# Last feed-forward stage: high and low parts of the input in one 512-column product

**Profile.** One profiled execution on the slowest core, in us unless ns is written; L12 is line 12 of the kernel. 1 busy time (PEld: TensorE's weight loads), 2 busy tenths in 40 slices (PEclk: granted clock), 3 DMA queues, 4 the chain that ended last, 5 costly groups with the idle time before them and its releaser, 6 DMA issues.

```text
span 2210.8 us, 29923 instructions
## 1 busy us (share of the span) xinstructions
PE 2194.7 (99%) x12317; PEld 1914.9 (87%) x12317; DVE 1391.8 (63%) x1924; ACT 919.2 (42%) x1388; POOL 209.3 (9%) x313
## 2 busy tenths in 40 slices
PE   8999999999999999999999999999999999999999
PEld 7888888888888888888888898888889899999997
DVE  6988822677666565586762277665237868677754
ACT  4322212567644454332222153222126766555442
POOL 0000000000432340000000000000000034330000
PEclk9999999999999999999999999999999999999999
DMA  9776522221212222355543236565332243346864
GB/s 327 213 234 189 182 95 96 78 77 41 94 59 78 84 68 79 112 172 171 174 150 110 98 111 196 179 185 170 109 97 82 64 130 115 115 133 188 243 186 157
DMA packets 300385, 300.86 MB, mean 136 GB/s; under 512 B 9648, under 2 KB 267288, under 8 KB 300248
## 3 DMA queue, kind: packets, MB, share of 16 engines
q1 hardware_dynamic: 299648, 298.69, 43.6%
q10 hardware_dynamic: 600, 0.25, 0.0%
HBM read 297.86 MB, written 1.05 MB: 135 GB/s over the span
## 4 chain that ended last, share of the span: by engine, by line
PE 91%; DVE 4%; ACT 2%; DMA 1%; issue 1%; POOL 0%; SPq 0%; ACTq 0%; DVEq 0%
PE PS L1952 14%; PE PS L1953 14%; PE PS L1958 14%; PE PS L1938 6%; PE PS L1940 6%; PE PS L1939 6%; PE PS L1972 5%; PE PS L1977 5%; PE PS L1973 5%; PE PS L2518 2%; PE PS L2595 1%; PE PS L2096 1%; PE PS L2092 1%; PE PS L2091 1%; PE PS L2052 1%; PE PS L2529 1%
## 5 line engine op out<-in xcount | busy, mean ns | idle before, releaser
L1216 DVE TENSOR_TENSOR WL<-raw,WH 128x1024 fp32r<-128x1024 f32 x392 | 474.3, 1247 | 335.1 <-ACT WH L737 334.8
L737 ACT CAST WH<-raw 128x1024 fp32r<-128x1024 f32 x392 | 392.2, 1047 | 370.0 <-PE PS L1940 259.5
L1952 PE MATMUL PS<-hH,WH 128*128 128x512 f32 (+1 forms) x1536 | 541.3, 363 | 0.6 <-DVE sg L1486 0.6
L1953 PE MATMUL PS<-hL,WH 128*128 128x512 f32 (+1 forms) x1536 | 538.1, 360 | 0.0
L1958 PE MATMUL PS<-hH,WL 128*128 128x512 f32 (+1 forms) x1536 | 335.0, 360 | 0.0
L1952 PEld LDWEIGHTS PS<-hH,WH 128*128 128x128 f32 x1536 | 290.1, 189 | 44.8 <-DVE sg L1486 1.0
L1953 PEld LDWEIGHTS PS<-hL,WH 128*128 128x128 f32 x1536 | 290.1, 189 | 43.7 <-issue 0.7
L1958 PEld LDWEIGHTS PS<-hH,WL 128*128 128x128 f32 x1536 | 263.9, 189 | 43.7
L1244 DVE SCALAR_TENSOR_TENSOR mraw<-mraw,cst 128x1024 f32<-128x1024 f32 x196 | 242.2, 1278 | 17.4 <-DMA mraw<-in_w_mod 15.3
L1938 PE MATMUL PS<-hidH,WH 128*128 128x512 f32 (+1 forms) x576 | 214.4, 372 | 0.0
L1939 PE MATMUL PS<-hidL,WH 128*128 128x512 f32 (+1 forms) x576 | 213.9, 371 | 0.0
(11 more groups left out here) (290 smaller groups left out, 3559.0 us busy)
## 6 DMA issues: line engine op xcount, KB each, us to landing
raw<-in_ffn_w SPq DMA_DIRECT2D x176, 512.0 KB, 5.2
mraw<-in_w_mod SPq DMA_DIRECT2D x132, 512.0 KB, 4.7
raw<-in_w_in SPq DMA_DIRECT2D x52, 1024.0 KB, 5.3
raw<-in_ffn_w SPq DMA_DIRECT2D x44, 1024.0 KB, 4.9
raw<-in_w_branch_attn SPq DMA_DIRECT2D x8, 1024.0 KB, 5.1
raw<-in_w_branch_gla SPq DMA_DIRECT2D x8, 1024.0 KB, 5.1
raw<-in_w_out SPq DMA_DIRECT2D x8, 1024.0 KB, 5.1
mfirst_b<-in_w_mod SPq DMA_DIRECT2D x8, 512.0 KB, 11.8
```

What stands on the lines that cost most here:

```text
L737: nc.scalar.copy(half(WH, n % 2, e, rows), half(raw, n % 2, e, rows)).then_inc(hi_ready, 1)
L1216: nc.vector.tensor_tensor(half(WL, n % 2, e, rows), half(raw, n % 2, e, rows), half(WH, n % 2, e, rows).bitcast(F32), ALU.subtract).then_i ...
L1952: mm(o, wh[:, kt, cols], rh[:, kt, 0:T], start=kt == 0, stop=False)
L1953: mm(o, wh[:, kt, cols], rl[:, kt, 0:T], start=False, stop=False)
```

**Old kernel.**

| What | us |
|---|---|
| median of 3 runs | 2213.15 (2212.89 to 2213.57) |
| profiled execution | 2212.61, span 2210.8 |
| PE busy | 2194.7 (99%) |
| PE weight loads busy | 1914.9 (87%) |
| VectorE (DVE) busy | 1391.8 (63%) |
| ScalarE (ACT) busy | 919.2 (42%) |
| chain that ended last, share of PE | 91% |

**Reference program.**

```python
def modulate(h, shift, scale):
    return h * (1 + scale) + shift

def swiglu(h, w13, w2):
    up, gate = jnp.split(h @ w13, 2, axis=-1)
    return (jax.nn.silu(gate) * up) @ w2
...
        x = x + 0.5 * m[8] * swiglu(modulate(rmsnorm(x, norm_w[l, 2]), m[6], m[7]), ffn2_w13[l], ffn2_w2[l])
```

**Modification.** In the stage k = 3 the low part of the input is stored in the unused columns S to T2 of `hH`, beside the high part. From the second unit on, `wh` is multiplied with all 512 columns at once, and `wl` with the first 256. The sum over columns of both halves is made afterwards: ScalarE copies the second halves of the gate and the up bank to `sg`, VectorE adds the first halves, and Silu and product read `sg`. The first unit keeps products of 256 columns in the new places. The order of VectorE's steps in a group changes for k = 3: the weight preparation comes ahead of the first product. Banks are paired anew (0, 1 and 2, 3), and a unit waits for `side_sum` instead of `gated_a` and `gated_b`. Two semaphores of the start of the kernel are dropped or merged.

```diff
@@ ScalarE, ffn
+                    def silu(e):
+                        act.wait_ge(half_done, 2 * (u + e + 1))
+                        if e == 0 and g:
+                            act.wait_ge(hid_lo, g)
+                        if k == 3:
+                            nc.scalar.copy(sg[:, e, :].rearrange("p (a c) -> p a c", a=2), PS[:, 2 * e:2 * e + 2, S:T2]).then_inc(side_low, 1)
+                            act.wait_ge(side_sum, 2 * i + e + 1)
+                        src = sg[:, e, 0:T] if k == 3 else PS[:, e, 0:T]
+                        nc.scalar.activation(sg[:, e, 0:T], src, ACT.Silu).then_inc(silu_done, 1)
+
+                    silu(0)
                     prep(u + 2, rows=i == GROUPS - 1)
...
+                    silu(1)
@@ VectorE, norm
-                    nc.vector.scalar_tensor_tensor(hL[:, kt, own], sq[:, kt, own], shift[:, kt, c:c + 1],
+                    dst = hL[:, kt, own] if two else hH[:, kt, S:T2]
+                    nc.vector.scalar_tensor_tensor(dst, sq[:, kt, own], shift[:, kt, c:c + 1],
@@ VectorE, ffn
+                def sides(f):
+                    e = f % 2
+                    o = sg[:, e, :].rearrange("p (a c) -> p a c", a=2)
+                    dve.wait_ge(side_low, f + 1)
+                    nc.vector.tensor_tensor(o, o, PS[:, 2 * e:2 * e + 2, 0:S], ALU.add).then_inc(side_sum, 1)
+
+                def up(e):
+                    return sg[:, e, S:T2] if k == 3 else PS[:, 2 + e, 0:T]
...
                     mods(2 * i)
+                    if k == 3:
+                        sides(2 * i)
+                        prep(u + 2, rows=i == GROUPS - 1)
+                        dve.wait_ge(side_sum, 2 * i + 1)
                     dve.wait_ge(silu_done, 2 * g + 1)
-                    nc.vector.tensor_tensor(sg[:, 0, 0:T], sg[:, 0, 0:T], PS[:, 2, 0:T], ALU.mult).then_inc(gated_a, 1)
-                    prep(u + 2, rows=i == GROUPS - 1)
+                    nc.vector.tensor_tensor(sg[:, 0, 0:T], sg[:, 0, 0:T], up(0), ALU.mult).then_inc(gated_a, 1)
+                    if k < 3:
+                        prep(u + 2, rows=i == GROUPS - 1)
                     mods(2 * i + 1)
+                    if k == 3:
+                        sides(2 * i + 1)
+                        dve.wait_ge(side_sum, 2 * i + 2)
@@ TensorE
+            def side_tile(n, m, o, step=nothing):
+
+                wh, wl = weights(n % 2)
+                cols = slice(m * P, (m + 1) * P)
+                pe.wait_ge(hi_ready, 2 * n + m + 1)
+                for kt in range(KT - 1):
+                    mm(o, wh[:, kt, cols], hH[:, kt, :], start=kt == 0, stop=False)
+                    if kt in (2, 5):
+                        step()
+                pe.wait_ge(lo_ready, 2 * n + m + 1)
+                for kt in range(KT):
+                    mm(o[:, 0:S], wl[:, kt, cols], hH[:, kt, 0:S], start=False, stop=False, skip_group_check=True)
+                    if kt == 1:
+                        step()
+                mm(o, wh[:, KT - 1, cols], hH[:, KT - 1, :], start=False, stop=True).then_inc(half_done, 1)
...
                 for f in range(2, FT):
-                    pe.wait_ge((gated_a, gated_b)[f % 2], g0 + f // 2)
+                    if k == 3:
+                        pe.wait_ge(side_sum, f - 1)
+                    else:
+                        pe.wait_ge((gated_a, gated_b)[f % 2], g0 + f // 2)
...
-                    unit_cols(n + f, 2 + f % 2, hH, hL, T, step=-2, between=steps)
+                    if k == 3:
+                        side_unit(n + f, 1 + 2 * (f % 2), steps)
+                    else:
+                        unit_cols(n + f, 2 + f % 2, hH, hL, T, step=-2, between=steps)
```

More of the change, by code:

```diff
@@ L238, in hybrid_backbone @@
         mod_sum = sem("mod_sum")
-        fold_in = sem("fold_in")
         mod_turned = sem("mod_turned")
         mod_parts = sem("mod_parts")
+        side_low = sem("side_low")
+        side_sum = sem("side_sum")
         x_t = sem("x_t")
         x_ready = sem("x_ready")
-        eps_ready = sem("eps_ready")
         cst_zero = sem("cst_zero")
@@ L455, in mod_sums, with beside @@
             return mraw[:, 1, c * D:(c + 1) * D]
+        def beside(n):
+            return n >= START[("ffn_in", 3)]
         ADDED = 6
@@ L561, in _ @@
             sp.dma_start(lmask_f[:], a["c_lmask"]).then_inc(lmask_in, 16)
-            sp.dma_start(fold_f[:], a["c_fold"]).then_inc(fold_in, 16)
+            sp.dma_start(fold_f[:], a["c_fold"]).then_inc(lmask_in, 16)
             sp.dma_start(negsink[:], a["attn_sink"].rearrange("l h -> (l h)").partition_broadcast(P)).then_inc(const_in, 16)
@@ L644, in _ @@
             nc.gpsimd.memset(qeps, P * EPS)
-            nc.gpsimd.memset(epsc[:, 1:2], 1.0).then_inc(eps_ready, 1)
+            nc.gpsimd.memset(epsc[:, 1:2], 1.0)
             nc.gpsimd.memset(cst[:], 0.0).then_inc(cst_zero, 1)
@@ L743, in _ @@
                                  ACT.Silu).then_inc(cond_silu, 1)
-            act.wait_ge(eps_ready, 1)
             def square(n, kt, c=None):
@@ L843, in ffn @@
                         nc.scalar.copy(x_tok[i - 1], PS[:, 2 + 2 * i:4 + 2 * i, :].rearrange("p a (b c) -> p (a b) c", b=2)).then_inc(xtok_done, 1)
-                    act.wait_ge(half_done, 2 * (u + 2))
-                    nc.scalar.activation(sg[:, 1, 0:T], PS[:, 1, 0:T], ACT.Silu).then_inc(silu_done, 1)
+                    silu(1)
                     act.wait_ge(gated_b, g + 1)
@@ L1484, in ffn @@
                     mods(2 * i)
+                    if k == 3:
+                        sides(2 * i)
+                        prep(u + 2, rows=i == GROUPS - 1)
+                        dve.wait_ge(side_sum, 2 * i + 1)
                     dve.wait_ge(silu_done, 2 * g + 1)
-                    nc.vector.tensor_tensor(sg[:, 0, 0:T], sg[:, 0, 0:T], PS[:, 2, 0:T], ALU.mult).then_inc(gated_a, 1)
-                    prep(u + 2, rows=i == GROUPS - 1)
+                    nc.vector.tensor_tensor(sg[:, 0, 0:T], sg[:, 0, 0:T], up(0), ALU.mult).then_inc(gated_a, 1)
+                    if k < 3:
+                        prep(u + 2, rows=i == GROUPS - 1)
                     mods(2 * i + 1)
+                    if k == 3:
+                        sides(2 * i + 1)
+                        dve.wait_ge(side_sum, 2 * i + 2)
                     dve.wait_ge(silu_done, 2 * g + 2)
-                    nc.vector.tensor_tensor(sg[:, 1, 0:T], sg[:, 1, 0:T], PS[:, 3, 0:T], ALU.mult).then_inc(gated_b, 1)
+                    nc.vector.tensor_tensor(sg[:, 1, 0:T], sg[:, 1, 0:T], up(1), ALU.mult).then_inc(gated_b, 1)
                     if late(2 * i + 1):
@@ L1904, in _ @@
                     nc.vector.tensor_scalar(negsink[:], negsink[:], -1.0, None, ALU.mult)
-                    dve.wait_ge(fold_in, 16)
+                    dve.wait_ge(lmask_in, 16 * 2)
                     nc.vector.tensor_copy(fold[:], fold_f[:])
-                    dve.wait_ge(lmask_in, 16)
                     nc.vector.tensor_copy(lmask[:], lmask_f[:]).then_inc(lmask_ready, 1)
@@ L1934, in _, with nothing @@
             mm = nc.tensor.matmul
+            def nothing():
+                pass
             def mm3(o, wh, wl, ah, al, start, stop, rest=False):
@@ L1987, in cols_high @@
                     mm(o, wh[:, kt, cols], hH[:, kt, own], start=kt == 0, stop=False)
-                    mm(o, wl[:, kt, cols], hH[:, kt, own], start=False, stop=False)
+                    mm(o, wl[:, kt, cols], hH[:, kt, own], start=False, stop=beside(n) and kt == KT - 1)
             def cols_low(n, kt, c, end, bank, step=1):
@@ L1993, in cols_low @@
                 for m in range(2):
-                    ins = mm(PS[:, bank + m * step, own], wh[:, kt, m * P:(m + 1) * P], hL[:, kt, own], start=False, stop=kt == KT - 1)
+                    if beside(n):
+                        ins = mm(PS[:, bank + m * step, S:T2], wh[:, kt, m * P:(m + 1) * P], hH[:, kt, S:T2], start=False, stop=kt == KT - 1,
+                                 skip_group_check=True)
+                    else:
+                        ins = mm(PS[:, bank + m * step, own], wh[:, kt, m * P:(m + 1) * P], hL[:, kt, own], start=False, stop=kt == KT - 1)
                     if end:
@@ L2012, in rows_low, with side_unit @@
                     ins.then_inc(half_done, 2)
+            def side_tile(n, m, o, step=nothing):
[12 more added lines that the diff above has]
+                mm(o, wh[:, KT - 1, cols], hH[:, KT - 1, :], start=False, stop=True).then_inc(half_done, 1)
+            def side_unit(n, bank, steps):
+                for m in range(2):
+                    side_tile(n, m, PS[:, bank - m, :], step=lambda: steps.pop(0)())
+                    if m == 0:
+                        steps.pop(0)()
             def first_two(norm, high, low, bank, way):
@@ L2029, in first_two @@
                     for m in range(2):
+                        if beside(n):
+                            side_tile(n + 1, m, PS[:, bank + m * way, :])
+                            continue
```

(10 more changed lines are left out.)

**Predicted.** It took TensorE to set the time where the change acts, with VectorE's round too long beside the modulation steps: 2213.15 - 6.7 of shorter tiles + 6.5 of stalls = about 2213 us, range 2207.5 to 2217.5.

**Effect.** Change in run time: +0.16%.

The kernel got slightly slower: 2216.36 us median (2215.53 to 2218.42, 22 runs) against 2212.94 us (2212.44 to 2213.78, 22 runs) of the kernel before on the same chips, a ratio of 1.0016 with a 95% interval of 1.001 to 1.0022. The profiled execution has a span of 2214.1 us, 3.3 us more than before. The granted clock is 1.00 in both profiled executions. In 8 of the 22 runs of the changed kernel the granted clock is 0.999 and the time 2217.2 to 2218.4 us; the other 14, at 1.00, have a median of 2216.0 us, so that about 0.4 us of the 3.4 us comes with those 8, and why was not followed.

A forecast was written before the change was run, and what follows sets the result against it.

The forecast's parts named there:

- The stalls: TensorE at the weight casts in units 7 to 13: 6 to 7 us of new waiting, then undisturbed units.
- the round: VectorE's steps for two units: 10.3 us against TensorE's 10.9; with modulation steps in units 3 to 10, 12.9 us.
- four rounds of 2.0 us: Units 3 to 10: VectorE with modulation steps takes 2.0 us too long against TensorE, four times.
- 1.8 us of lead: Units 3 to 10: about 1.8 us of lead covers the first overlong turn of VectorE.
- the row addition: VectorE, on top of the modulation steps: a further 1.2 us towards TensorE's waiting at the weight casts.
- The gain of the products: TensorE's tiles with 512-column products: 2.72 us instead of 2.88, so 42 tiles save 6.7 us.
- Full DMA engines: Stretch with the modulation steps: DMA share 1.02 at 279 GB/s eats TensorE's lead; no separate size given.
- The rival to slower: Handovers make two units 11.8 us even without modulation; last five rounds lose 0.9 us each, 2218 us; slower by over 0.2%: 0.16.

**Why the prediction was right about the stalls and wrong about the gain.**

**The outcome and its cause.** Making high and low part in one 512-column product shortens TensorE's tiles, and the kernel still becomes 3.4 us slower (2216.4 against 2212.9 us), because the copy, the addition and the waits between them make one round of VectorE and ScalarE (their steps for two units) 12.68 us long where VectorE also carries the modulation steps, while TensorE needs 11.17 us. TensorE then starts late by 6.4 us in sum, at three weight casts and before the modulation sum. With VectorE's eight modulation steps cut to 32 columns these stalls vanish and the kernel takes 2210.07 us; with their loads cut instead it takes 2216.39 us, as with the whole change. What part of the 12.68 us is due to the new order of VectorE's steps alone, without copy and addition, was not tried.

**The stalls: the round is right, their sum partly by luck.** The prediction followed one round of VectorE through its program order, got 10.3 us without a modulation step and 12.9 us with two, against 10.9 us of TensorE, and expected 6 to 7 us of stalls at the casts in units 7 to 13 and none later. Measured: 12.68 us a round, late starts at units 7, 9 and 11 of 1.4 us each, 2.1 us more before the modulation sum in unit 11, none afterwards.

The sum of 6.4 us hides errors that cancel. At the casts the prediction had four rounds of 2.0 us, less 1.8 us of lead, plus 1.2 us for the row addition; measured were 1.5 us a round, 4.3 us of late casts, and no stall from the row addition (it starts at 2092.71 us, and TensorE runs without a gap from 2091.37 us). The wait before the modulation sum stood in no term. The last modulation step comes behind two low parts in VectorE's order, and the sum needs it:

```profile
2084.53 2.36 DVE L1225 TENSOR_TENSOR WL<-raw,WH 128x1024 fp32r<-128x1024 f32 x2 [0.26 <-ACT WH L741]
2086.81 1.28 DVE L1253 SCALAR_TENSOR_TENSOR mraw<-mraw,cst 128x1024 f32<-128x1024 f32 x1
```

The Trainium skill, "TensorE: Matmul & The Clock Gate", section "Architectural detail: the array is 16× 32×32, not 1× 128×128", says that VectorE and ScalarE work their queues strictly in order. The trace agrees for VectorE: in the kernel after, its addition at 2068.57 us starts as the modulation step before it ends (2067.37 us, 1.28 us long), although ScalarE's copy that it needs had been made 2.4 us before (at 2065.58 us, 0.57 us long).

**The gain of the products: wrong, and this is the step that failed.** The prediction took a wide product as 0.220 us, a tile as 2.72 us and the sum as 42 x 0.16 = 6.7 us. The trace after has 2.793 us a tile, 0.087 us less than before, 3.65 us in sum. With the modulation steps cut, so that TensorE has no stalls, narrow products took 2213.54 us and wide ones 2210.07 us, 3.5 us less. The chain of the kernel after shows both prices:

```profile
2097.12 1.61 PE PS L2053 x7
2098.72 0.95 PE PS L2058 x8
```

That is 1.61 / 7 = 0.230 us for a wide product and 0.119 us for a narrow one. The rate of 0.220 came from counting: 224 records in 50 us, corrected by 1.5% for missing records. But of these 224 two are small products of the modulation totals, and products that only reach into the window (each record is 0.39 us long) are counted too, so the correction went the wrong way. Nor were records missing where the change acts: of the kernel before, the window from 2017.82 to 2146.87 us holds 1060 products, which is 22 x 48 and the 4 of the modulation sum. The starts of single products say it directly, in the chain of the kernel before, in a stage with 512 columns:

```profile
1165.47 0.23 PE PS L1953
1165.70 0.23 PE PS L1952
...
1167.06 0.23 PE PS L1952
```

The seven products that start from 1165.47 us to just before 1167.06 us are 0.227 us each. With that the gain would have been put at 42 x (2.88 - 8 x 0.227 - 8 x 0.12) = 4.4 us, with the measured 0.230 and 0.119 us at 3.7 us.

The error does not reach the total in full, though. A slower TensorE also falls back less behind VectorE: with 11.17 us for its two units instead of 10.9 us each of the four rounds is 0.3 us less too long. An estimate with both mended is 2213.15 - 3.7 + (6.5 - 1.2) = about 2215 us, slower than before. Most of what is left to the measured 2216.4 us is that the stalls, without the modulation sum, come to 5.3 us there, against 6.4 us of late starts and 0.3 us at the restarts. The runs show the same coupling: making the products narrow again cost 3.5 us without the modulation steps and only 1.9 us with them (2218.22 against 2216.36 us), since VectorE sets the start of the modulation sum either way (2088.41 us with narrow, 2088.14 us with wide products). So the rate alone did not turn the sign. Had a tile taken 2.72 us, only the 21 tiles behind the sum would have gained, 21 x 0.073 = 1.5 us: an estimated 2214.8 us, still above 2212.9.

The Trainium skill, "TensorE: Matmul & The Clock Gate", section "Back-to-back issue gap", gives about 216 ns for an isolated 512-column matmul and about 131 ns sustained. The trace agrees with neither: 227 to 230 ns here, for fp32r products.

**Full DMA engines: half right.** The prediction let the DMA engines, full before the change, take away some of the lead. In the changed kernel they don't matter: with the modulation loads cut to a sixteenth the time stays at 2216.39 us, and ScalarE's casts wait for a load only 0.2 us in sum in the changed kernel. They do matter as soon as VectorE's round is shortened: with the weight casts moved ahead of the wait for the addition the casts wait 9.9 us for loads, and the kernel takes 2214.01 us with full loads and 2211.15 us with cut ones.

**The rival to slower didn't come.** It had handovers make the round 11.8 us long even without modulation steps. The measured 12.68 us less two steps of 1.20 us from start to start leave 10.3 us, and from 2091.37 to 2150.03 us TensorE runs without a gap at 2.793 us a tile.

**What to carry to other kernels.**

A change that saves time on the engine at 99% and puts small work on the others has to be costed by the round: add up, in program order, the busy times and the forced waits of the helper engines for one turn of the loop, and compare with the main engine's turn, separately for each stretch with other work in it. VectorE at 63% of the span was the limit here for four rounds. Ask in each stretch which engine sets its end, too: a saving on the main engine there is given back as a longer wait (here 3.5 us of faster products were worth 1.9). And take the price of a product from the starts of neighbouring ones, not from a count in a window: here a rate 4% too low nearly doubled the gain, 6.7 us instead of 3.65.

**What the runs showed that was not expected.**

A 512-column product costs 0.227 us in a stream of its kind, 0.230 us in the tiles of seven wide, eight narrow and one more wide product, and a 256-column product 0.119 to 0.120 us. Two narrow products are therefore only 4% dearer than one wide (0.240 against 0.230 us). Why the mixed stream has the 0.003 us more was not tried.

A second limit can hide behind the first: cutting the modulation loads by a factor of 16 changed nothing with VectorE's round at 12.68 us (2216.36 to 2216.39 us) and gave 2.9 us with the casts moved ahead (2214.01 to 2211.15 us).
